# Order of work at the border between attention and MLP in an eight-core encoder layer

### What does this kernel compute?

```python
def post_block(x, mix, w_out, ln1_w, ln1_b, w_up, w_down, ln2_w, ln2_b):
    x = layer_norm(ALPHA * x + jnp.einsum('btm,md->btd', mix, w_out), ln1_w, ln1_b)
    h = jnp.square(jax.nn.relu(jnp.einsum('btd,df->btf', x, w_up)))
    return layer_norm(ALPHA * x + jnp.einsum('btf,fd->btd', h, w_down), ln2_w, ln2_b)

def reference(...):
    ...
        rq, rk, rv, rg, sq, sk, sv = in_proj(xp, pos_p, w_in[l])
        o_ret, s_fin = retention_prompt(rq, rk, rv)
        mix = jnp.concatenate([retention_out(o_ret, rg, ret_gn_w[l]), swa_prompt(sq, sk, sv, swa_sinks[l])], axis=-1)
        xp_new = post_block(xp, mix, w_out[l], ln1_w[l], ln1_b[l], w_up[l], w_down[l], ln2_w[l], ln2_b[l])
    ...
```

### What does the change do?

TensorE's list of the last step gets another order, the transposes of o for tile 13 (`o14`) and of q and k for the last tile (`qk16`) change places, and one half of an output projection stands between P's transposes and those of o. The last retention scores go to bank 2, and the wait for the residual of step 13 moves from the scores to the state products. On VectorE the residual of steps 13 and 14 is split into its additions and its statistics, with other work between. On ScalarE one exponential, two normalisations and a cast move to places between relus, and the last load of x waits for a residual addition. On GpSimd a reciprocal root, a mix product and squares change order.

```diff
-        TR = {..., "qk16": 12, "o14": 13, ...}
+        TR = {..., "o14": 12, "qk16": 13, ...}
+        def sc_bank(s):
+            return 2 if s == NS - 1 else B_SC
 ret_scores (TensorE)
-                if s >= 1:
+                if s == NS - 1:
+                    pe.wait_ge(v_tr, TR["o14"])
+                elif s >= 1:
                     pe.wait_ge(v_S, n_kv(s - 1))
-                if s >= 3:
+                if 3 <= s < NS - 1:
                     pe.wait_ge(v_oadd, 2 * (s - 3) + 2)
-                    ins = pe.matmul(PB[B_SC][0:R, ...
+                    ins = pe.matmul(PB[sc_bank(s)][0:R, ...
 ret_outputs, between the outputs and the state products
+                if s == NS - 1:
+                    pe.wait_ge(v_oadd, 2 * (s - 3) + 2)
 mlp_up
-                    pe.wait_ge(v_tr, TR["o14"])
+                    pe.wait_ge(v_mask, NS)
 TensorE, last steps
                 if not nxt:
-                    o_last(NS - 3)
                     out_proj(NS - 3, (0,))
...
-                if nxt:
-                    out_proj(s - 2)
                 if s == NS - 2:
+                    out_proj(s - 2, (0,))
                     P_next_to_last(0)
                     P_next_to_last(1)
+                    out_proj(s - 2, (1,))
+                    o_last(NS - 3)
                     qk_last()
+                elif nxt:
+                    out_proj(s - 2)
 ScalarE, next_loads
                     act.wait_ge(a_xb, NS)
+                    act.wait_ge(v_oadd, 2 * (NS - 4) + 1)
                     act.dma_start(out=yacc[:, s - 1, :], ...)
 ScalarE, steps
-                if s >= 3:
+                if 3 <= s < NS - 1:
                     ln_normalise(s - 3)
-                if s >= 2:
+                if 2 <= s < NS - 1:
                     exps(s, 1)
 ScalarE, relus
                 relu(0, fc)
+                if fc == 0:
+                    exps(NS - 1, 1)
                 if fc == 1:
                     sink_exp(NS - 1)
-            ln_normalise(NS - 3)
-            x1_cast(BLK[2][0])
+                if fc == 5:
+                    ln_normalise(NS - 4)
             for u in range(1, NU):
                 for fc in range(8):
                     relu(u, fc)
+                    if u == 1 and fc == 1:
+                        ln_normalise(NS - 3)
+                    if u == 1 and fc == 3:
+                        x1_cast(BLK[2][0])
 VectorE
+            def residual(s):
+                residual_adds(s)
+                residual_stats(s)
                 row_max(s, 0)
-                if s == NS - 1:
-                    residual(NS - 4)
...
                 ret_mask(s)
+                if not nxt:
+                    residual_adds(NS - 4)
+                    state_update(s)
                 row_max(s, 1)
                 if nxt:
                     rope_k(s + 1)
-                state_update(s)
+                    state_update(s)
...
                     P_next_copy(1)
+                    o_copy(NS - 3)
                     qk_last_copy()
-                    o_copy(NS - 3)
+                elif nxt:
+                    residual(s - 2)
                 else:
-                    residual(s - 2)
+                    residual_stats(NS - 4)
+                    residual_adds(NS - 3)
             values_normalise(NS - 2)
             P_copy(0)
             P_copy(1)
+            residual_stats(NS - 3)
             o_copy(NS - 2)
 GpSimd
             state_scale(NS - 1)
-            ln_rstd(NS - 4)
             sink_logits(NS - 1)
...
-            square(0, 0)
-            square(0, 1)
-            mix(NS - 1)
-            square(0, 2)
-            ln_rstd(NS - 3)
-            for fc in range(3, 8):
+            for fc in range(8):
                 square(0, fc)
+                if fc == 3:
+                    mix(NS - 1)
+                    ln_rstd(NS - 4)
                 if fc > 3:
                     load_down(0, fc - 4)
+            ln_rstd(NS - 3)
```

More of the change, by code:

```diff
@@ L415, in build_nc @@
         TR = {"sq0": 1, "sq1": 2, "Pf0": 3, "sq2": 4, "Pf1": 5, "qk0": 6, "qk1": 7, "qk2": 8, "sq16": 9, "P15a": 10, "P15b": 11,
-              "qk16": 12, "o14": 13, "P0": 14, "P1": 15, "o15": 16, "mix": 17, "o16": 18}
+              "o14": 12, "qk16": 13, "P0": 14, "P1": 15, "o15": 16, "mix": 17, "o16": 18}
         def n_sq(s):
@@ L563, in ret_scores @@
                     pe.wait_ge(d_qkT[p], n_qkT(s))
-                if s >= 1:
+                if s == NS - 1:
+                    pe.wait_ge(v_tr, TR["o14"])
+                elif s >= 1:
                     pe.wait_ge(v_S, n_kv(s - 1))
-                if s >= 3:
+                if 3 <= s < NS - 1:
                     pe.wait_ge(v_oadd, 2 * (s - 3) + 2)
                 for h in range(4):
-                    ins = pe.matmul(PB[B_SC][0:R, h * 128:h * 128 + R], lhsT=qkT[p][:, 4 + h, 0:R], rhs=qkT[p][:, h, 0:R],
+                    ins = pe.matmul(PB[sc_bank(s)][0:R, h * 128:h * 128 + R], lhsT=qkT[p][:, 4 + h, 0:R], rhs=qkT[p][:, h, 0:R],
                                     start=True, stop=True)
@@ L1398, in ret_mask @@
                 cm = cm_s.rearrange("p (h n) -> p h n", h=4) if s == 0 else h4(C("cm"))
-                TT(scT[0:R, :, 0:R], h4(PB[B_SC][0:R, :])[:, :, 0:R], cm, op=ALU.mult).then_inc(v_mask, 1)
+                TT(scT[0:R, :, 0:R], h4(PB[sc_bank(s)][0:R, :])[:, :, 0:R], cm, op=ALU.mult).then_inc(v_mask, 1)
             def state_update(s):
@@ L1446, in residual, with residual_adds @@
             def residual(s):
+                residual_adds(s)
+                residual_stats(s)
+            def residual_adds(s):
                 t = tile_of(s)
@@ L1455, in residual, with residual_stats @@
                                              op1=ALU.add).then_inc(v_oadd, 1)
+            def residual_stats(s):
+                t = tile_of(s)
                 dve.wait_ge(v_oadd, 2 * s + 2)
@@ L1458, in residual @@
                     dve.wait_ge(g_lrs, s)
-                ln_stats(s, yacc[:, t, :], R)
+                ln_stats(s, yacc[:, t, :], rows_of(t))
             def ln_stats(n, src, R):
```

### Where does the old version spend its time?

How to read it: one execution, slowest core, us unless ns; L and a number is a source line. 1 busy time by engine, 2 the same in 40 slices (tenths; PEclk the granted TensorE clock), 3 DMA queues, 4 the chain that set the end, 5 groups by cost and what they waited for, 6 DMA issues and landing times.

```text
span 758.5 us, 14588 instructions; the slowest of 8 cores (755.1 to 758.5 us)
## 1 busy us (share of the span) xinstructions
PE 724.9 (96%) x4410; PEld 364.2 (48%) x4410; DVE 383.1 (51%) x943; ACT 276.9 (37%) x612; POOL 439.1 (58%) x554
## 2 busy tenths in 40 slices
PE   5887999999999999999999999999999999999995
PEld 2433455555555545554455554455554445445452
DVE  0376888998899885432221132221122222765756
ACT  1426656665665545252112211112221212433341
POOL 7253688788788887748343433323542223666664
PEclk8999999999999999999999999999999999999998
DMA  9999777789678698633970554100573000111213
GB/s 154 181 241 260 145 145 141 163 181 179 145 173 163 128 115 154 98 67 36 175 117 1 57 73 67 28 1 1 58 108 58 0 1 1 57 56 64 84 57 138
DMA packets 113884, 77.21 MB, mean 102 GB/s; under 512 B 78992, under 2 KB 99024, under 8 KB 113808
## 3 DMA queue, kind: packets, MB, share of 16 engines
q0 software_dynamic: 25776, 27.53, 25.1%
q1 hardware_dynamic: 81984, 32.10, 20.8%
q10 hardware_dynamic: 6048, 16.64, 7.5%
HBM read 71.57 MB, written 9.47 MB: 107 GB/s over the span
## 4 chain that ended last, share of the span: by engine, by line
PE 78%; DMA 12%; DVE 3%; POOL 3%; issue 3%; ACT 1%; DVEq 0%; POOLq 0%; ACTq 0%; SPq 0%
PE pb L892 27%; PE pb L859 27%; PE pb L477 15%; PE pb L728 6%; DMA WA<-w_in 6%; DMA WA<-w_up 3%; DMA x1T<-x1bf 2%; DMA mixT<-mix_tm 1%; PE pb L636 1%; PE pb L678 1%; DVE yacc L1499 1%; POOL WA L1665 1%; DVE ylst L1505 0%; POOL qk_tm L1674 0%; PE pb L869 0%
## 5 line engine op out<-in xcount | busy, mean ns | idle before, releaser
L1887 POOL TENSOR_TENSOR hT<-hr 128x384 bf16<-128x384 bf16 (+2 forms) x160 | 140.5, 881 | 209.2 <-ACT hr L1115 208.5
L859 PE MATMUL pb<-x1T,WA 128*128 128x384 bf16 (+2 forms) x1120 | 201.4, 339 | 3.0 <-DMA x1T<-x1bf 1.6
L1115 ACT ACTIVATE hr<-pb 128x384 bf16<-128x384 f32 (+2 forms) x160 | 82.7, 518 | 283.1 <-PE pb L859 279.4
L477 PE MATMUL pb<-WA,xT 128*128 128x512 bf16 (+1 forms) x768 | 168.4, 366 | 2.6 <-ACT v L1064 1.5
L1499 DVE TENSOR_TENSOR yacc<-yacc,pb 128x512 f32<-128x512 f32 x90 | 61.7, 686 | 193.2 <-PE pb L892 193.1
L859 PEld LDWEIGHTS pb<-x1T,WA 128*128 128x128 bf16 x1120 | 108.5, 98 | 93.6 <-issue 7.4
L892 PE MATMUL pb<-WB,hT 128*128 128x512 bf16 x512 | 113.0, 379 | 0.0
L892 PE MATMUL pb<-WA,hT 128*128 128x512 bf16 x512 | 113.0, 379 | 0.0
L477 PEld LDWEIGHTS pb<-WA,xT 128*128 128x128 bf16 x768 | 71.3, 98 | 73.8 <-issue 9.2
L892 PEld LDWEIGHTS pb<-WA,hT 128*128 128x128 bf16 x512 | 50.1, 98 | 59.7
L892 PEld LDWEIGHTS pb<-WB,hT 128*128 128x128 bf16 x512 | 50.1, 98 | 59.7
(11 more groups left out here) (180 smaller groups left out, 791.9 us busy)
## 6 DMA issues: line engine op xcount, KB each, us to landing
yacc<-xp ACTq DMA_DIRECT2D x16, 512.0 KB, 6.2
y_p<-yacc SPq DMA_DIRECT2D x15, 512.0 KB, 2.7
WA<-w_up POOLq DMA_DIRECT2D x14, 512.0 KB, 11.6
yacc<-xpt ACTq DMA_DIRECT2D x13, 512.0 KB, 5.1
WA<-w_in POOLq DMA_DIRECT2D x4, 1024.0 KB, 33.4
WA<-w_down POOLq DMA_DIRECT2D x8, 512.0 KB, 7.4
WB<-w_down POOLq DMA_DIRECT2D x8, 512.0 KB, 8.2
yacc<-w_out POOLq DMA_DIRECT2D x2, 1024.0 KB, 47.6
```

Source lines behind the costliest of these rows:

```text
L477: ins = pe.matmul(PB[bank_of(s, name)][proj_rows(s, name), 0:c1 - c0], lhsT=x_of(s)[:, kc, 0:R], rhs=w_in_sb(name)[:, kc, :], start=(kc == ...
L859: ins = pe.matmul(PB[up_bank(fc)][:, 0:ncol], lhsT=wup(bi, fc // 2)[:, kc, fc % 2 * 128:fc % 2 * 128 + 128], rhs=x1T[b][:, kc, :], start=( ...
L1115: act.activation(hr[n % 2][:, 0:ncol], PB[up_bank(fc)][:, 0:ncol], AF.Relu).then_inc(a_hr, 1)
L1887: TT(hT[u % 2][:, fc, 0:ncol], hr[n % 2][:, 0:ncol], hr[n % 2][:, 0:ncol], op=ALU.mult).then_inc(g_hT, 1)
```

### How long did it take before?

| | before |
|---|---|
| time, median of 3 runs | 760.01 us (759.73 to 761.41) |
| time of the profiled execution | 760.0 us |
| its span, slowest core (core 3) | 758.5 us |
| spans of the 8 cores | 755.1 to 758.5 us |
| TensorE matmul busy | 724.9 us, 96% |
| VectorE busy | 383.1 us, 51% |
| ScalarE busy | 276.9 us, 37% |
| GpSimd busy | 439.1 us, 58% |
| mean granted TensorE clock, core 3 | 0.991 |

### What did the forecast say?

TensorE was taken to bound the kernel where the change acts; four waits removed, 0.9 + 0.5 + 0.3 + 0.2 = 1.9 us, gave 758.1 from 760.0 us. With 1.6 us likeliest, it predicted 758.4 us, range 757.4 to 760.1.

### Did it help?

New time over old: 1.0023, so close to no change.

| | before | after |
|---|---|---|
| time, medians of the same session (20 runs each) | 760.29 us | 762.47 us |
| ratio after to before | | 1.0023 (1.0013 to 1.0034) |
| spans of the 8 cores, profiled execution | 755.1 to 758.5 us | 754.1 to 759.9 us |
| x loads of the last two tiles issued, core 3 | 286.04 and 286.46 us | 281.75 and 283.42 us |
| issue to landing, transpose of mix of tile 15, mean of 8 cores | 6.4 us (3.5 to 8.3) | 11.6 us (9.4 to 13.2) |

The account below looks back on a forecast made before the run.

Parts of the forecast that it names:

- four waits of TensorE: Border, core 3: 0.9 us swaT copy of tile 13, 0.5 residual sum, 0.3 P copies, 0.2 relu; all gained, 1.9 us.
- The w_up load is issued ahead of the changed part: First up unit: w_up lands as before; on core 3 an earlier start lengthens its 0.52 us wait, keeping 0.2 us gain.
- The slowest core decides: Across cores: time falls less than other spans if core 3 is late in every execution; likeliest gain 1.6 us.
- No other gaps of note: After the border: the rest is two-layer MLP work without other notable gaps, so every gap removed moves all that follows.
- The way to slower: One x load some 3 us earlier beside w_up delays its last slice 2 us on the slowest core: about 761.8 us.

Follow-up runs that it names:

- the kernel with the loads behind the fifth relu: The change, with the two loads of x issued behind the fifth relu of the first up unit (about 292 us): 760.24 us, ratio 0.9994 to the kernel before.

### Why was the prediction wrong?

The prediction was 758.4 us, faster, with a range of 757.4 to 760.1 us. The kernel became slower, by a ratio of 1.0023, with 762.47 us against 760.29 us for the kernel before.

The main cause is the time at which two loads of x (the input of the last two tiles, 512 KB each) go out. The change removes a normalisation from ahead of them on ScalarE, and they are issued at 281.75 and 283.42 us of the span on core 3 instead of 286.04 and 286.46. There they are in flight together with the DMA transpose of mix of tile 15, the joined output of the two token mixers (6.4 us from issue to landing before, 11.6 us after, means of the 8 cores) and with the four slices of w_up, the weights of the first up products (slowest 15.9 us before, 19.3 us after). Put back to their old time, with all else of the change kept, the kernel took 759.68 us, 0.9983 (0.9969 to 0.9996) of the kernel before. Put early in the kernel before, with nothing changed but a wait of the second load for a residual addition, they made it slower by 1.0040 (1.0025 to 1.0056). The profiles, one execution each, go along: in the four kernels with these loads late the transpose took 5.2 to 6.4 us and the slowest slice 13.2 to 15.9 us in the mean of the cores, in the two with the loads early 10.3 and 11.6 us, and 17.9 and 19.3 us.

- **A gain of 1.9 us at the border between attention and MLP, from four waits of TensorE.** Three of the four went on every core, and TensorE's busy time between 262 and 287 us on core 3 rose by 1.7 us, from 23.14 to 24.86. The fourth, 0.2 us for a relu, became 1.25 us on a core that lost nothing to the two transfers, since the normalisation that was moved now waits for GpSimd between two relus. The net gain of such a core is then about 0.7 us: 1.7, less the rise of 1.05. So this term was too large even without the loads; with the loads put back the kernel gained 1.3 us by the ratio (0.3 to 2.4).
- **The w_up load is issued ahead of the changed part, so it lands when it did, and only core 3 has a wait for it.** This is the step that failed. The issue on core 3 was nearly the same (274.57 and 275.02 us), and on that core so was the time to landing (21.96 and 22.49 us). But over the eight cores the slowest slice took 3.4 us more in the mean, and cores 2, 3 and 4 waited 2.8 to 3.0 us for it, where before core 3 alone had waited, 0.5 us. The landing of a load depended here on what was issued behind it while it was in flight.
- **The mix transpose was not in the sum at all.** GpSimd's last mix product waits for it. The transpose is short, and before the change no wait named it. But its slack was small: on core 3 it landed at 291.1 us and the mix product that overwrites its source started at 291.96. Landing 5 us later, it held GpSimd's list for 1.6 to 3.6 us on six of eight cores, and through squares and relus it held TensorE.
- **The slowest core decides.** This was right, and matters more than was allowed for. Cores 2, 3 and 4 lost 2.8 to 3.0 us to w_up and had spans of 759.2 to 759.9 us, while cores 5 and 6, with neither wait, ended at 754.5 and 754.1 us. Core 7 came to 758.8 us otherwise, with 2.3 us for relus and 1.9 us for a transpose of x1. The cores reach the border up to 3 us apart, and in this execution the wait for w_up fell on the three latest. That is no rule: in the kernel before with the loads early, two of the three latest cores had no such wait.
- **No other gaps of note.** TensorE's longest wait from 262 to 385 us on core 3 was left out: 1.6 us up to 376.52 us, for a transpose of x1 that landed 13.4 us after its issue, where the median of ten such was 3.2 us. It was 1.6 us on this core after the change too, so it does not explain the loss, but it is nearly as long as the whole gain that was forecast.
- **The way to slower was named but given little weight.** The prediction said that one load of x, issued about 3 us earlier beside w_up, could delay the last slice on the slowest core and give about 761.8 us, 1.8 us over the kernel before. This is nearly what happened, with two loads and a second victim. Slower by over 0.2% was given a chance of 0.05, and no row had been read of how long other transfers take beside such a load.

The sizes of the packets fit the direction. This is the DMA view of core 3 in the kernel before for 255 to 300 us (packets, MB, share of the engines). Going by the engines that issue them, q10 has the loads of x, q0 the weight loads, and q1 the transposes and the output writes:

```profile
q0 software_dynamic: 4221, 2.22, 45.7%
q1 hardware_dynamic: 5456, 1.61, 22.1%
q10 hardware_dynamic: 592, 2.07, 12.1%
```

A packet of q10 has about 3.5 KB (2.07 MB over 592), one of q0 about 0.5 KB, and one of q1 0.3 KB. The Trainium skill ("DMA: Bandwidth & Descriptors", section "Queues, rings and completion order") states that each DMA engine goes round between the queues it has work for, a packet at a time. By that rule a queue of large packets moves more bytes in its turn than one of small packets. The delay seen here has that direction, but no run measured the turns, and the rule gives no size. The rows let one estimate what queueing behind the loads alone would cost: q10 moved about four loads of x in 12.1% of 45 us, so two of them take about 2.7 us of the engines' time. The transpose landed 5.1 us later, which is more than that.

What stays open: by what mechanism the loads delay the other transfers, how the loss divides between the w_up slices and the transpose, since no run moved one of them alone, why the cores differ so within one execution, and what the change would bring with GpSimd's list relieved.

### What carries over to other kernels?

When an instruction is moved, look at what stood behind it in the same list: a DMA issue that follows goes out earlier, and an unplanned earlier load can cost more than the wait that was removed. Before counting a gain, list the transfers in flight in that stretch and who waits for each, the short ones too, since a transpose that never showed a wait can have little slack (0.9 us on core 3 here). With eight cores, read the slowest and the latest, not the mean: here the mean of the cores stayed (757.4 and 757.5 us) and the slowest lost 1.2 us (759.7 and 760.9 us).

### What did the runs show of the hardware?

The transpose of mix of tile 15 (128 rows of 512 bf16 columns) landed in 2.5 to 8.3 us in the four kernels that issue the x loads 3 us or more behind it, and took 7.3 to 14.7 us in the two that issue them ahead of it or beside it.

The landing of a load can differ by a factor of two between the cores of one execution, which all run the same program. The slowest w_up slice (512 KB) took 12.4 to 22.5 us by core after the change, and 11.7 to 22.0 us before it.

TensorE's granted clock fell at one gap of 2.1 us and not at another. On core 2 after the change the stretch with a gap of 2.12 us and the one behind it were granted 0.90 and 0.84 in the mean, between the levels of 2.4 and 1.2 GHz (columns: stretch, length, busy time of TensorE with its matmuls, granted clock, DMA share, GB/s):

```profile
287.00:293.00 6.00, 5.34 (x60) 1.00 1.06 159
293.00:300.00 7.00, 4.88 (x24) 0.90 0.50 109
300.00:306.00 6.00, 6.00 (x37) 0.84 0.61 105
306.00:320.00 14.00, 13.70 (x99) 1.00 0.77 107
```

```profile
297.75 4.66 PE L866 MATMUL pb<-x1T,WA 128*128 128x416 bf16 x16 [2.12 <-DMA WA<-w_up]
```

The 16 matmuls took 4.66 us, where core 3 took 2.97 us behind a gap of 2.11 us with 1.00 granted. So the lower clock added 1.7 us to a wait of 2.1 us on one core and nothing on another. With the loads put early in the kernel before, core 0 paid 1.5 us in the same way behind a gap of 3.0 us (4.46 against 2.97 us). A gap of 2.54 us ahead of 379.27 us, on core 5 of the kernel with the loads behind the fifth relu, left the stretch of 345 to 385 us at 1.00.
